# Expert weights loaded in two transfers of 1 MB instead of one of 2 MB

## The edit

From block 9 on (the tenth), a block's load becomes two loads of 1 MB: the first 2048 columns of each partition, which are the first two of the half product's four k steps, and the last 2048. The first is issued when TensorE has done the first two k steps of the half product that used the area last, the second when it has done all four. A new semaphore `begun` counts the second k steps. TensorE still waits for both loads before a half product; the count that it waits for is adapted. The semaphore `pick_first` is merged into `oh_ready`, with the counts adapted. The first nine blocks are loaded as before, and so is what follows the experts.

```diff
+        self.begun = sem("begun")
...
-        loads_of = [len([i for i in range(6 * E - 1) if i % DEPTH == k]) for k in range(6)]
+        def parted(i):
+
+            return DEPTH <= i < 6 * E - 1
+
+        def landed(n, s):
+
+            i = turn_of(n, s)
+            return 16 * sum([1 + parted(k) for k in range(i % DEPTH, i + 1, DEPTH)])
+
+        loads_of = [sum([1 + parted(i) for i in range(k, 6 * E - 1, DEPTH)]) for k in range(6)]
...
-            def load(e, r, first=0):
+            def halves(e, r, s, begun, sig, count):
+
+                sp.wait_ge(S.begun, begun)
+                sp.dma_start(place(r, s)[:, 0:2048], weights(e, s)[:, 0:2048]).then_inc(arrival(r, s), 16)
+                sp.wait_ge(sig, count)
+                sp.dma_start(place(r, s)[:, 2048:4096], weights(e, s)[:, 2048:4096]).then_inc(arrival(r, s), 16)
+
+            def load(e, r, first=0, apart=True):
 
                 for s in range(first, 6):
-                    sp.wait_ge(used[(s + 3) % 6], e if s >= 3 else e - 1)
-                    sp.dma_start(place(r, s), weights(e, s)).then_inc(arrival(r, s), 16)
+                    sig, count = used[(s + 3) % 6], (e if s >= 3 else e - 1)
+                    if apart:
+                        halves(e, r, s, 6 * e + s - 8, sig, count)
+                    else:
+                        sp.wait_ge(sig, count)
+                        sp.dma_start(place(r, s), weights(e, s)).then_inc(arrival(r, s), 16)
             sp.wait_ge(S.lg_mm, 2)
             general(1, 3)
             for i in range(10, 14):
-                sp.wait_ge(used[i - 10], 1)
-                general(i // 6, i % 6)
-            load(2, 2, first=2)
+                halves(i // 6, i // 6, i % 6, i - 9, used[i - 10], 1)
+            load(2, 2, first=2, apart=True)
...
                         last = mm(PS[CAP * h:CAP * (h + 1), bank, :], src[:, k, f:f + CAP], ...)
+                    if k == 1 and r is not None:
+                        last.then_inc(S.begun, 1)
                 return last
...
-                    pe.wait_ge(arrival(r, s), 16 * (4 * q + turn_of(r, s) // DEPTH + 1))
+                    pe.wait_ge(arrival(r, s), landed(n, s))
```

More of the change, by code:

```diff
@@ L176, in __init__ @@
         self.oh_ready = sem("oh_ready")
-        self.pick_first = sem("pick_first")
         self.rk_mm = sem("rk_mm")
@@ L554, in _ @@
             for i in range(10, 14):
-                sp.wait_ge(used[i - 10], 1)
-                general(i // 6, i % 6)
-            load(2, 2, first=2)
+                halves(i // 6, i // 6, i % 6, i - 9, used[i - 10], 1)
+            load(2, 2, first=2, apart=True)
             for r in range(3, 8):
-                load(r, r)
+                load(r, r, apart=True)
             with sp.Fori(1, 4) as t:
@@ L921, in rows @@
                 if isinstance(n, int) and n == 0:
-                    pe.wait_ge(S.pick_first, 1)
+                    pe.wait_ge(S.oh_ready, 2)
                 else:
@@ L1628, in _ @@
                 ins = TT(pick[:, :, o * CAP:(o + 1) * CAP], slots, rank[:, :, o:o + 1].to_broadcast([P, 3, CAP]), ALU.is_equal)
-                ins.then_inc(S.oh_ok if o else S.pick_first, 1)
+                ins.then_inc(S.oh_ok if o else S.oh_ready, 1)
             v.wait_ge(S.rk_mm, 2)
```

## The computation

```python
def expert_rows(args):          # for each expert e, its tokens' rows
    xblk, e = args
    gu = xblk @ w_gu[e] + b_gu[e]                  # 1024 x 2048
    gate = jnp.minimum(gu[:, :D_FF], SWIGLU_LIMIT)
    up = jnp.clip(gu[:, D_FF:], -SWIGLU_LIMIT, SWIGLU_LIMIT)
    hmid = (up + 1.0) * (gate * jax.nn.sigmoid(SWIGLU_ALPHA * gate))
    return hmid @ w_down[e] + b_down[e]            # 1024 x 1024
```

## Baseline

| what | value |
|---|---|
| median of 3 runs (lowest to highest) | 1355.98 us (1355.56 to 1359.44) |
| the profiled execution, its own time | 1359.66 us |
| its span in the profile | 1357.7 us |
| TensorE matmuls busy (PE) | 1319.8 us, 97% |
| VectorE, ScalarE busy | 368.6 us, 215.8 us |
| queue of SyncE and its kind (q1) | 34500 packets, 470.43 MB, 83.0% of 16 engines' span |
| HBM read and written over the span | 430 GB/s |
| chain that ended last | PE 79%, DMA 15%, DVE 3%, ACT 2% |

### Profiler output for the unedited kernel

The page is one execution under the profiler, slowest core; times in us unless marked ns, Lnnn a source line. Parts: engine busy times, 40 slices in busy tenths (PEclk is TensorE's granted clock), DMA queues, the critical chain, the costliest instruction groups (busy, mean ns, idle before and its releaser), DMA issues.

```text
span 1357.7 us, 15414 instructions
## 1 busy us (share of the span) xinstructions
PE 1319.8 (97%) x6613; PEld 676.8 (50%) x6613; DVE 368.6 (27%) x509; ACT 215.8 (16%) x394; POOL 25.3 (2%) x50
## 2 busy tenths in 40 slices
PE   9999999999999999999999999999999999999987
PEld 7787788888873333333333333333333333233336
DVE  3078735221331212222121221212222121221223
ACT  3312045322020110101101101010010000010021
POOL 0000121100000000000000000000000000000000
PEclk9999999999999999999999989999999999999999
DMA  9999999989969999999999999999999999999970
GB/s 390 353 307 382 349 387 375 306 310 387 403 282 394 428 426 429 425 429 426 428 427 426 429 426 428 426 428 425 429 426 428 426 429 427 427 427 426 429 314 34
DMA packets 50054, 531.48 MB, mean 391 GB/s; under 512 B 5373, under 2 KB 5885, under 8 KB 20997
## 3 DMA queue, kind: packets, MB, share of 16 engines
q1 hardware_dynamic: 34500, 470.43, 83.0%
q10 hardware_dynamic: 13841, 54.68, 11.3%
q0 software_dynamic: 1648, 5.39, 1.2%
HBM read 525.10 MB, written 59.00 MB: 430 GB/s over the span
## 4 chain that ended last, share of the span: by engine, by line
PE 79%; DMA 15%; DVE 3%; ACT 2%; issue 0%; SPq 0%; POOL 0%; ACTq 0%; DVEq 0%
PE PS L908 40%; PE PS L611 14%; DMA ring<-in_wexp 9%; PE PS L966 4%; PE PS L927 4%; PE PS L807 3%; DMA HL<-in_wexp 3%; DMA extra<-in_w_ple_gate 2%; PE PS L1096 2%; PE PS L830 2%; PE PS L948 2%; DVE ring L1443 1%; PE PS L915 1%; ACT Zb L1320 1%; PE PS L699 1%; PE PS L628 1%
## 5 line engine op out<-in xcount | busy, mean ns | idle before, releaser
L908 PE MATMUL PS<-ring,Zb 128*64 128x512 f32 x2048 | 458.0, 596 | 7.7 <-DMA ring<-in_wexp 6.4
L908 PEld LDWEIGHTS PS<-ring,Zb 128*64 128x64 f32 x2048 | 142.2, 137 | 279.8 <-issue 259.4
L611 PE MATMUL PS<-HL,ring 128*128 128x264 f32 x1024 | 233.9, 388 | 0.0
L611 PEld LDWEIGHTS PS<-HL,ring 128*128 128x128 f32 x1024 | 194.2, 191 | 33.2 <-issue 0.4
L1679 DVE COPY attT<-PS 64x512 f32<-64x512 f32 x32 | 21.9, 683 | 325.2 <-PE PS L908 325.2
L1328 ACT ACTIVATE Zb<-Zb 128x512 f32<-128x512 f32 x32 | 20.1, 630 | 445.2 <-DVE Zb L1659 445.2
L908 PE MATMUL PS<-Zb 128*64 128x512 f32 x344 | 77.9, 594 | 2.6 <-DMA Zb<-in_wexp 2.6
L908 PE MATMUL PS<-HL,Zb 128*64 128x512 f32 x336 | 76.0, 594 | 2.6 <-DMA HL<-in_wexp 2.5
L908 PE MATMUL PS<-extra,Zb 128*64 128x512 f32 x336 | 77.2, 601 | 1.4 <-DMA extra<-in_wexp 1.4
L1649 DVE TENSOR_TENSOR xc<-xc,PS 128x528 f32<-128x528 f32 x64 | 44.8, 701 | 108.4 <-PE PS L966 106.4
L966 PE MATMUL PS<-Zb,attT 128*128 128x264 f32 x240 | 71.6, 419 | 0.0
(11 more groups left out here) (263 smaller groups left out, 946.5 us busy)
## 6 DMA issues: line engine op xcount, KB each, us to landing
ring<-in_wexp SPq DMA_DIRECT2D x128, 2048.0 KB, 29.9
Zb<-in_wexp SPq DMA_DIRECT2D x21, 2048.0 KB, 30.6
extra<-in_wexp SPq DMA_DIRECT2D x21, 2048.0 KB, 31.2
HL<-in_wexp SPq DMA_DIRECT2D x21, 2048.0 KB, 30.8
ring<-in_win SPq DMA_DIRECT2D x16, 2048.0 KB, 12.6
out_kvs<-in_cache ACTq DMA_DIRECT2D x8, 4032.0 KB, 33.5
out_kvs<-in_cache ACTq DMA_DIRECT2D x8, 1984.0 KB, 16.9
ring<-in_kt SPq DMA_DIRECT2D x2, 2048.0 KB, 16.0
```

The source lines that it names most:

```text
L611: last = mm(PS[:, z_bank(n), 0:T], w[:, k, t * P:(t + 1) * P], hT[:, k, :], start=(k == 0), stop=(k == KT - 1))
L908: last = mm(PS[CAP * h:CAP * (h + 1), bank, :], src[:, k, f:f + CAP], part(k, h) if alone else w[:, k, h * CH:(h + 1) * CH], start=(not se ...
```

## Forecast, written ahead of the run

The prediction took the DMA engines to bound the expert stage once their backlog had formed. Earlier issue gave 1355.98 - 1.75 = 1354.2 us, with little rate loss expected; it predicted 1354.5 us, between 1349 and 1367 us.

## Timing with the edit

Slower: a run takes 0.83% more time than it did.

The change makes the kernel slower: 1368.71 us (median of 4 runs, 1367.35 to 1370.29) against 1356.1 us (median of 4, one run more than in the table above), a ratio of 1.0083 with a 95% interval of 1.007 to 1.0095. That is 12.6 us.

A forecast was written before the change was run, and what follows sets the result against it.

The forecast's parts named there:

- What bounds the stage: Expert stage: DMA engines limit at 428 GB/s, 58.9 us per pair of experts against about 55 us of TensorE's work.
- The step that failed: "so I expect little loss": Loads in 8 KB runs: little rate loss expected, from 424 GB/s in the 10 to 12 us window.
- The other side: Saturated loading: fixed cost per packet or completion, rate down 1%, 9 us more, 1363 us; slower by over 0.3%: chance 0.30.
- The gain of 1.75 us: Early dry gaps, 405 to 430 us: first halves issued 1.75 us earlier move the whole stream of loads ahead once.

## Looking back

### Why the prediction was wrong

**The main cause.** The kernel became 12.6 us slower because each partition's piece of a load is 8 KB in place of 16 KB, and each piece costs its DMA engine about 9 ns beyond its bytes (where on its way the 9 ns arise, no run shows). With one load of 2 MB per block as before, but in pieces of 8 KB, the kernel took 1370.71 us and the plateau of the DMA rate fell from 427 to 421 GB/s; with pieces of 4 KB it took 1396.88 us at 409 GB/s. A block of 2.10 MB takes 74 ns longer, by the bytes moved from 600 to 1200 us, and 180 blocks arrive between the first expert's first product and the last half product but two: 180 x 0.074 = 13.3 us, of the 13.5 us by which that stretch grew. (The stretch is read from one execution of each kernel, and the 12.6 us from the medians.)

**What bounds the stage: right.** The prediction read from a DMA rate of 428 GB/s with engines fully busy that the stage is bound by transfers and the end follows from the last weights' arrival. So it was: the loss in rate came out at the end nearly whole, TensorE's waits for expert weights went from 12.9 to 25.4 us, and the compute behind the last waits kept its length.

**The step that failed: "so I expect little loss".** The prediction saw that pieces would be halved, and set the cost in the likeliest case to nothing; in its place stood 74 ns per block. It did so from one window of 2 us, 10 to 12 us, in which a load with 8 KB pieces passed at 424 GB/s. In fact only 51 of that load's 128 pieces started in this window, among those of another load; the other 77 started in the 2 us before, at 406 GB/s. And such a window can't tell 1.5%, as its neighbours in the trace of the kernel before show:

```profile
8.00:10.00 2.00, 0.87 (x5) 0.42 (x4) 1.67 (x2) 1.08 (x1) 0.00 (x0) 1.00 1.03 406
...
12.00:14.00 2.00, 1.98 (x9) 1.72 (x10) 0.00 (x0) 1.18 (x1) 0.74 (x1) 1.00 1.06 450
14.00:16.00 2.00, 2.00 (x11) 1.71 (x10) 1.37 (x1) 1.97 (x4) 0.00 (x0) 1.00 1.09 467
16.00:18.00 2.00, 2.00 (x11) 1.71 (x10) 1.97 (x2) 1.79 (x4) 0.00 (x0) 1.00 0.98 418
```

The last three read 450, 467 and 418 GB/s, above and below the plateau of 427; the last two hold hardly anything but pieces of 16 KB. The difference that mattered, 6 GB/s, is an eighth of the 49 GB/s between these two. "DMA share" was no help: it reads 1.01 before and after, since an engine counts as busy during the fixed cost too. (It adds up the recorded times of packets. Over 600 us a share above 1 isn't rounding at the edges: the records overlap a little.)

The recorded times of single packets in the trace of the kernel before would have told the price. Of its 512 packets of 8 KB 442 took 309 ns, and those of 16 KB most often 611 ns, so two of 8 KB take 7 ns longer than one of 16 KB. An estimate from these is 8 x 7 = 56 ns per block and some 10 us for 180 blocks.

**The other side: the right mechanism at too small a size.** The prediction named, as the strongest way to a slower kernel, a fixed cost per packet or per completion that takes 1% of the rate, 9 us; it had no row for that size. It was the packet, and the size was 1.5%, 13.5 us of a stretch of 898. The completion is ruled out: two loads of 1 MB, issued together, and one load of 2 MB in the same 8 KB pieces both ran at 421 GB/s.

**The gain of 1.75 us: not shown.** The first half load is in fact issued earlier, 1.97 us after the first expert's product starts, in place of 3.69 us. The prediction let the whole stream move ahead by that. With both loads issued only when TensorE was through, the kernel took 1369.9 us, within the measurement's uncertainty of the 1368.71 us of the change, and the stretch from the first product to the last but two wasn't longer (911.2 us against 911.9). A gain of that size isn't excluded either: the two kernels with 8 KB pieces and the early start took 1368.71 and 1368.05 us, the two without it 1369.9 and 1370.71 us. The trace of the change shows where a lead can have gone. In the first 40 us behind the first product its DMA engines were busy for 0.97 of the time in place of 0.93 in the kernel before, but moved 380 GB/s in place of 379. Where the queue had run short, the first packets of the next load took up to 2.1 us each. In the kernel before these come in one group in each gap, about 4.7 and 26 us behind the first product, and in the change in two, about 3 and 6, 25 and 28 us. In these 40 us the packets that took over 1.2 times their usual time took 2.9 us more than usual per engine, in place of 1.5. So dry time became slow time. That this ate the lead is read from one trace of each kernel, and no run shows it by itself.

**The size of the cost per packet.** The runs put the cost at 74 ns for 8 more packets per engine and block and at 147 ns for a further 16, so it goes by their number; from 427.3 to 421.0 GB/s is 1.5%. The Trainium skill's page "DMA: Bandwidth & Descriptors" tells, in "Why small descriptors are slow (HBM only)", of a fixed overhead of about 3 cycles per packet beside a cycle for each 32 bytes. An estimate by that page is 3 cycles on 256 for 8 KB and on 512 for 16 KB, 0.6% more, some 5 us of 898; the runs agree with the kind of cost and not with its size, and the measurement decides. The same page of the Trainium skill, in "Anatomy of one DMA — SWDGE (gpsimd) path", calls the bubble of a semaphore write on trn2 tiny, about one cycle. That section is on loads that GpSimd issues, and here SyncE issues them; the equal rate of one load and of two per block, 421 GB/s, agrees.

### What to carry to other kernels

In a stage in which the DMA engines are busy throughout, count the contiguous pieces of every transfer: splitting loads along the free dimension shortens them, and here halving 16 KB pieces cost 1.5% of the rate, quartering them 4.3%. Issuing loads sooner gave a saturated queue no gain that these runs could show; look first at how much time the engines stand dry, and weigh that against what the split does to every later load. For a price of 1% read a long plateau or the recorded times of single packets, not a window of a few microseconds.

### What the runs showed of the hardware

- A fixed cost of about 9 ns per contiguous piece and DMA engine still showed between pieces of 16 and 8 KB: 427, 421 and 409 GB/s for 16, 8 and 4 KB pieces, 9.3 ns for each of the first 8 more per engine and block and 9.2 for each of the next 16.
- The number of loads for the same pieces (182 more of them) and the pitch of the rows in memory (16 KB, or none) changed nothing that can be measured: 421 GB/s in all four kernels with 8 KB pieces.
- Where the queue had run short, the first packets of the next load took up to 2.1 us each, against 0.31 us for most packets of 8 KB.
